# Three quarters of a recurrent branch moved from layer 1's mixer into layer 0's down projections

## What was changed

Layer 1's recurrent branch is now cut into 16 steps of 128 channels and 512 tokens, in the order of token blocks. Blocks 0 to 2 (12 steps) run in layer 0's MLP, beside the down projections of blocks 1 to 3; only block 3 (4 steps) stays in the mixer. The three last inputs of each convolution (halo) and the scan's last value are kept for each channel group. Each of the three down stages gets 4 gate projections ahead of it, 4 input projections after its first eighth, and 8 gate matmuls between later groups; two more weight tiles are loaded in each. The gated results wait in freed tiles of x and go to mixT by DMA after layer 0's MLP. In the attention sweep the steps of block 3 lie in the phase ahead of it and in head 0, and the projections of later heads are spread anew.

```diff
     def mlp_up(l, n):
+                    if l == 0 and n >= 2 and f < 3:
+                        pe.wait_ge(S["ii"], 4 * (n - 1))
...
+            GATE_AT = {0: (0, 0), 1: (0, 1), 4: (1, 0), 5: (1, 1), 8: (2, 0), 9: (2, 1), 16: (3, 0), 17: (3, 1)}
+
             def mlp_down(l, n):
+                lru = l == 0 and n >= 1
+                if lru:
+                    for c in range(4):
+                        lru_g(4 * (n - 1) + c)
+                after = 0
                 for hf in range(2):
                     for fg in range(4):
...
                             ins.then_inc(S["dn"], 1)
+                            if lru and (hf or fg):
+                                after += 1
+                                if after in GATE_AT:
+                                    c, which = GATE_AT[after]
+                                    lru_gate(4 * (n - 1) + c, which)
+                        if lru and hf == 0 and fg == 0:
+                            for c in range(4):
+                                lru_x(4 * (n - 1) + c)
+                            lru_gate(4 * (n - 1), 0)
...
+            def lru_gate(it, which):
+                pe.wait_ge(S["tailp"], 16 * 16)
+                pe.wait_ge(S["xcb"], it + 1)
+                if which:
+                    pe.wait_ge(S["rr"], it + 1)
+                e.matmul(x_bank(it)[:, :], lhsT=bd[:, which, it % 4, :], rhs=XCb, start=True, stop=True).then_inc(S["ri"], 1)
...
     # ScalarE, in the MLP of layer 0, between the up and the down part of a block
+                    if lru:
+                        for c in range(4):
+                            lru_g(i0 + c)
+                        lru_xh(i0)
+                        lru_r(i0)
+                        lru_i(i0)
+                        lru_xh(i0 + 1)
+                        lru_ln(i0)
+                        lru_root(i0)
+                        lru_r(i0 + 1)
+                        lru_i(i0 + 1)
+                        lru_xh(i0 + 2)
+                        lru_ln(i0 + 1)
+                        lru_root(i0 + 1)
+                        lru_r(i0 + 2)
+                        lru_i(i0 + 2)
+                        lru_xh(i0 + 3)
                     for t4 in range(4):
                         k = 16 * l + 4 * n + t4
...
+                    if lru:
+                        lru_ln(i0 + 2)
+                        lru_root(i0 + 2)
+                        lru_r(i0 + 3)
+                        lru_i(i0 + 3)
+                        lru_ln(i0 + 3)
+                        lru_root(i0 + 3)
...
     # VectorE, the same place
+                    if lru:
+                        lru_conv(i0)
+                        lru_in(i0)
+                        lru_conv(i0 + 1)
+                        lru_scan(i0)
+                        lru_in(i0 + 1)
+                        lru_conv(i0 + 2)
+                        lru_scan(i0 + 1)
+                        lru_in(i0 + 2)
                     for t4 in range(4):
                         weigh0(l, n, t4)
+                    if lru:
+                        lru_conv(i0 + 3)
+                        lru_scan(i0 + 2)
+                        lru_in(i0 + 3)
+                        lru_scan(i0 + 3)
...
     # TensorE, layer 1's mixer
-            for it in range(16):
+            for it in range(12, 16):
                 lru_g(it)
-                if it == 3:
-                    lru_x(0, 0)
-                if it == 7:
-                    lru_x(0, 1)
...
             for s in range(8):
                 for u in range(CU):
...
-                        if u == 9:
-                            lru_x(s + 2, 0)
-                        if u == 10:
-                            lru_x(s + 2, 1)
-                    if s < 7:
-                        if u == 4:
-                            lru_gate(s + 1, 0)
-                        if u == 6:
-                            lru_gate(s + 1, 1)
+                    if s == 0 and u in (0, 1):
+                        lru_gate(14, u)
+                    if s == 0 and u in (6, 9):
+                        lru_gate(15, (u - 6) // 3)
+                    if (s, u) in CA_P:
+                        ca_proj(*CA_P[s, u])
                     ca_pv(s, u)
...
     # SyncE, ahead of layer 1
+                    sp.wait_ge(S["dn"], 128)
+                    sp.wait_ge(S["mg"], 12)
+                    for b in range(3):
+                        e.dma_start(out=mixT[:, 4:8, blk(b)], in_=lru_out[b]).then_inc(S["mo"], 16)
```

More of the change, by code:

```diff
@@ L40 @@
 SLOT = (1, 0, 2, 3)
-L_OUT, L_UP, L_DN = {}, {}, {}
+L_OUT, L_UP, L_DN, L_G, L_X = {}, {}, {}, {}, {}
 for _l in range(2):
     if _l == 1:
-        LCV, LG, LCQ, LCK, LX = range(len(LOADS), len(LOADS) + 5)
-        LOADS += [CV_IN1 + _i for _i in (2, 3, 0, 1, 4)]
+        LCV, L_G[3], L_X[3], LCQ, LCK = range(len(LOADS), len(LOADS) + 5)
+        LOADS += [CV_IN1 + _i for _i in (2, 3, 4, 0, 1)]
     for _h in range(2):
@@ L54 @@
             for _f in range(4):
+                if _l == 0 and _n and _m == 0 and _f < 2:
+                    (L_G, L_X)[_f][_n - 1] = len(LOADS)
+                    LOADS.append(CV_IN1 + 3 + _f)
                 L_DN[_l, _n, _m, _f] = len(LOADS)
@@ L284, in build_program @@
-        kT2 = [car.take([T], BF16) for _ in range(2)]
-        XC = car.take([1024], F32)
-        stage = [car.take([T], F32) for _ in range(2)]
+        xz = x_tm[:, :, :].rearrange("p a b -> p (a b)").bitcast(BF16)
+        rel_f = x_tm[:, 6:8, :].rearrange("p a b -> p (a b)").rearrange("p (h b) -> p h b", h=8)
+        car = Carver(4096, xz, 4 * 4096)
+        XC = car.take([512], F32)
+        XCb = car.take([512], BF16)
+        RR = [car.take([512], F32) for _ in range(2)]
+        II = car.take([512], F32)
@@ L288, in v_ones, with gated @@
+        MM = car.take([512], F32)
+        den = Carver(2 * 4096, xz, 4 * 4096).take([T], F32)
+        lru_out = [Carver(t * 4096, xz, (t + 1) * 4096).take([4, 512], BF16) for t in (0, 4, 5)]
+        stage = [Carver(t * 4096, xz, (t + 2) * 4096).take([T], F32) for t in (4, 12)]
+        v2 = Carver(6 * 4096, xz, 12 * 4096).take([NT * 4, 3, 64], BF16)
+        kT2 = [Carver(t * 4096, xz, (t + 1) * 4096).take([T], BF16) for t in (14, 15)]
         def v_ones(kt, h):
             return v2[:, 4 * kt + h // 2, h % 2:h % 2 + 2, :].rearrange("p a b -> p (a b)")
+        def gated(it):
+            b, c = it // 4, it % 4
+            return lru_out[b][:, c, :] if b < 3 else mixT[:, 4 + c, blk(3)]
@@ L353, in build_program, with x_bank @@
         CA_END = [max(i for i, un in enumerate(CA_UNITS) if un[0] == nb) + 1 for nb in range(NB)]
-        LSTEPS = [(c, n) for c in range(4) for n in range(NB)]
-        def half(t):
-            return t // 2, slice(t % 2 * 1024, t % 2 * 1024 + 1024)
+        GBANK = (3, 1, 2, 0)
+        CA_P = {(0, 10): (1, 0, 0)}
+        for _u, _g in zip((1, 2, 3, 4, 6, 7, 9), ((1, 0, 1), (1, 1, 0), (1, 1, 1), (1, 2, 0), (1, 2, 1), (1, 3, 0), (1, 3, 1))):
+            CA_P[1, _u] = _g
+        for _s in range(2, 6):
+            for _i, _u in enumerate((1, 4, 6, 9)):
+                CA_P[_s, _u] = (_s // 2 + 1, 2 * (_s % 2) + _i // 2, _i % 2)
+        def x_bank(it):
+            return banks[GBANK[it % 4] if it < 12 else it % 2]
         def two(b):
@@ L377, in w_free @@
                 return S["cvp"], 16
-            if i == LG:
-                return S["cpv"], 6 * CU
+            for b in range(NB):
+                if i == L_G[b]:
+                    return S["gxg"], 4 * b + 4
+                if i == L_X[b]:
+                    return S["xp"], 4 * b + 4
             if i in (LCQ, LCK):
                 return S["cp"], 31 + (i - LCQ)
-            if i == LX:
-                return S["xp"], 16
             for (l, h), k in L_OUT.items():
@@ L416, in x_away @@
             def x_away(n):
-                for tt in range(max(X0, 4 * n), 4 * n + 4):
+                for tt in range(4 * n, 4 * n + 4):
                     sp.wait_ge(S["xu"], POST[0, 3] + tt + 1)
@@ L472, in sp_program @@
                 if l == 1:
-                    for i in (LCV, LG, LCQ, LCK):
+                    for i in (LCV, L_G[3], L_X[3], LCQ):
                         load(i)
@@ L476, in sp_program @@
                     norm_w(wpo, 1, 1, "wpo")
-                    for i in (LX, L_OUT[1, 0], L_OUT[1, 1]):
-                        load(i)
+                    sp.wait_ge(S["dn"], 128)
+                    sp.wait_ge(S["mg"], 12)
+                    for b in range(3):
+                        e.dma_start(out=mixT[:, 4:8, blk(b)], in_=lru_out[b]).then_inc(S["mo"], 16)
+                    load(LCK)
+                    sp.wait_ge(S["mo"], 16 * 3)
+                    e.dma_start(out=x_tm[:, 0, :], in_=xsp[tok(0), :]).then_inc(s_x0[0], 16)
+                    load(L_OUT[1, 0])
+                    load(L_OUT[1, 1])
+                    sp.wait_ge(S["mg"], 16)
+                    e.dma_start(out=x_tm[:, 1, :], in_=xsp[tok(1), :]).then_inc(s_x0[1], 16)
```

(198 more changed lines are left out.)

352 lines of the change are left out of this document (103 added, 249 removed).

## What the kernel has to compute

```python
def rglru_mixer(gate_in, x_in, conv_w, conv_b, w_a, b_a, w_x, b_x, lam):
    xc = causal_depthwise_conv(x_in, conv_w, width=4) + conv_b
    r = sigmoid(blockdiag(xc, w_a) + b_a)          # 8 blocks of 64 x 64
    i = sigmoid(blockdiag(xc, w_x) + b_x)
    log_a = LRU_C * r * log_sigmoid(lam)
    a = exp(log_a)
    b = sqrt(-expm1(2.0 * log_a)) * (i * xc)
    h = scan over time of h = a * h + b
    return h * gelu(gate_in)

for layer in range(2):
    h = rmsnorm(x, norm_w[layer, 0])
    # layer 0: gated linear attention and forgetting attention
    # layer 1: proj = h @ w_in_odd -> c_q, c_k, c_v, d_gate, d_in (512 columns each)
    #   out_c = chunk_rel_attention(c_q, c_k, c_v, rel_bias)    # 8 heads of 64
    #   out_d = rglru_mixer(d_gate, d_in, ...)
    mix = concatenate([...]) @ w_out
    x = x + rmsnorm(mix, norm_w[layer, 1])
    h = rmsnorm(x, norm_w[layer, 2])
    x = x + rmsnorm(square(relu(h @ w_up)) @ w_down, norm_w[layer, 3])
```

## The kernel as it stood

| what | us |
|---|---|
| median time | 1782.04 |
| the profiled execution's own time | 1780.62 |
| its span on the slowest core (the others 1769.9 to 1777.4) | 1779.1 |
| TensorE (PE) busy | 1617.2, 91% of the span |
| ScalarE (ACT) busy | 870.2, 49% |
| VectorE (DVE) busy | 797.4, 45% |
| GpSimd (POOL) busy | 94.9, 5% |

### Its profile

One profiled execution on the slowest core, in us unless ns is written; L12 is line 12 of the kernel. 1 busy time (PEld: TensorE's weight loads), 2 busy tenths in 40 slices (PEclk: granted clock), 3 DMA queues, 4 the chain that ended last, 5 costly groups with the idle time before them and its releaser, 6 DMA issues.

```text
span 1779.1 us, 25238 instructions; the slowest of 8 cores (1769.9 to 1779.1 us)
## 1 busy us (share of the span) xinstructions
PE 1617.2 (91%) x8244; PEld 765.2 (43%) x8408; DVE 797.4 (45%) x1066; ACT 870.2 (49%) x1630; POOL 94.9 (5%) x100
## 2 busy tenths in 40 slices
PE   4888799997999999999999987876899999999998
PEld 2444344443444444444444443433444444444443
DVE  4568745544841330523403355665684132241422
ACT  4656589996941340512405457668693132231321
POOL 0100000000002000000000101011000000000000
PEclk9999999999999999999999998987999999999999
DMA  9999999999999654453544000002514454454542
GB/s 276 112 120 105 156 110 108 108 164 180 123 217 208 183 178 158 156 208 142 190 146 133 18 1 0 1 1 95 186 52 154 160 195 151 172 178 162 190 165 96
DMA packets 81328, 242.73 MB, mean 136 GB/s; under 512 B 7713, under 2 KB 52018, under 8 KB 62642
## 3 DMA queue, kind: packets, MB, share of 16 engines
q1 hardware_dynamic: 32560, 186.72, 31.4%
q0 software_dynamic: 48448, 54.37, 26.2%
q10 hardware_dynamic: 194, 0.02, 0.0%
HBM read 272.87 MB, written 61.34 MB: 188 GB/s over the span
## 4 chain that ended last, share of the span: by engine, by line
PE 77%; ACT 8%; DVE 6%; issue 6%; DMA 3%; DVEq 0%; ACTq 0%; another core or an unknown queue 0%; SPq 0%
PE psum L931 25%; PE psum L900 22%; PE psum L874 4%; PE psum L836 3%; PE psum L1014 3%; PE psum L819 3%; PE psum L708 2%; PE psum L964 2%; PE psum L978 2%; PE psum L726 1%; ACT arena L1133 1%; PE psum L636 1%; PE psum L695 1%; PE psum L591 1%; PE psum L1061 1%
## 5 line engine op out<-in xcount | busy, mean ns | idle before, releaser
L900 PE MATMUL psum<-hT,wbuf 128*128 128x512 bf16 x2004 | 445.8, 381 | 4.5 <-DVE arena L1731 2.3
L931 PE MATMUL psum<-wbuf,mixT 128*128 128x512 bf16 x2007 | 441.0, 379 | 2.1
L931 PEld LDWEIGHTS psum<-wbuf,mixT 128*128 128x128 bf16 x2048 | 200.4, 98 | 241.6
L900 PEld LDWEIGHTS psum<-hT,wbuf 128*128 128x128 bf16 x2048 | 200.1, 98 | 240.5 <-issue 4.7
L1754 DVE TENSOR_TENSOR mixT<-ftmp 128x512 bf16<-128x512 f32 x256 | 176.3, 691 | 246.6 <-ACT ftmp L1352 246.6
L1352 ACT ACTIVATE ftmp<-psum 128x512 f32<-128x512 f32 x256 | 151.9, 597 | 262.5 <-PE psum L900 259.4
L1298 ACT ACTIVATE arena<-psum,ncum_p 128x512 bf16<-128x512 f32 (+1 forms) x320 | 171.5, 660 | 11.2 <-PE psum L821 7.2
L874 PE MATMUL psum<-wbuf,mixT 128*128 128x512 bf16 x498 | 117.6, 389 | 2.2 <-issue 1.6
L836 PE MATMUL psum<-arena,x_tm 128*128 128x512 bf16 (+3 forms) x310 | 107.3, 347 | 12.7 <-DVE arena L1670 5.7
L1369 ACT ACTIVATE arena<-psum 128x512 bf16<-128x512 f32 x32 | 19.1, 597 | 199.7 <-PE psum L931 199.7
L1739 DVE TENSOR_TENSOR arena<-psum,arena 128x512 f32<-128x512 f32 x32 | 22.1, 692 | 199.6 <-ACT arena L1369 199.6
(11 more groups left out here) (187 smaller groups left out, 1829.7 us busy)
## 6 DMA issues: line engine op xcount, KB each, us to landing
wbuf<-wsb SPq DMA_DIRECT2D x139, 1024.0 KB, 4.8
wsb<-w_up POOLq DMA_DIRECT2D x16, 1024.0 KB, 49.1
wsb<-w_dn POOLq DMA_DIRECT2D x16, 1024.0 KB, 58.5
x_tm<-x SPq DMA_DIRECT2D x28, 512.0 KB, 17.3
xsp<-x_tm SPq DMA_DIRECT2D x15, 512.0 KB, 9.0
x_tm<-xsp SPq DMA_DIRECT2D x15, 512.0 KB, 13.8
wsb<-w_in POOLq DMA_DIRECT2D x7, 1024.0 KB, 38.1
out<-x_tm POOLq DMA_DIRECT2D x12, 512.0 KB, 5.7
```

The costliest lines, as they stand in the source:

```text
L900: ins = e.matmul(banks[(2, 0, 1)[f % 3]][:, :], lhsT=wb(i)[:, c, tok(f % 4)], rhs=hT[:, c, blk(n)], start=(c == 0), stop=(c == 7))
L931: ins = e.matmul(banks[4 + t4][:, :], lhsT=uT[:, f, tok(t4)], rhs=wb(i)[:, f8, :], start=(fg == 0 and f8 == 0), stop=(fg == 3 and f8 == 7))
```

## Expected

TensorE was taken to bound the kernel before and after the move; 1782 us less 46 of mixer waits and clock plus 12 of new down-stage waits gave 1748 us, 8 times in 10 between 1729 and 1767.

## Timing with the edit

Run time went down by 0.79%.

| kernel | median of 20 runs, us | ratio to before, 95% interval |
|---|---|---|
| before | 1793.85 | |
| changed | 1778.58 | 0.9921 (0.9895 to 0.9948) |

The medians hold some disturbed runs, the ratio does not; 0.8% of the 1782 us of before is 14 us. The span of the profiled execution fell from 1779.1 to 1763.6 us on the slowest core, and from 1776.3 to 1763.6 us on core 6, on which the changed kernel is read here.

The account below looks back on a forecast made before the run.

Parts of the forecast that it names:

- The forecast gain of 34 us: Whole kernel: 1782 us less 46 saved in the mixer plus 12 paid in the down stages, 1748 us.
- What bounds the down stage: Layer 0's down stages: no room beside TensorE's own work, so about 47 us of moved work is paid in full.
- The two more weight tiles in each stage: Layer 0's down stages: the extra weight loads hide.
- The waits that leave the mixer: Layer 1's mixer: six of seven tanh waits go; 27 us waits, 15 clock, some 4 shorter LRU waits, 46 in all.
- the step that failed: Mixer: TensorE waits 31.3 us for the r gate's tanh, behind scan, product and table load; six of seven waits go.
- The waits for exponentials "mostly stay": Mixer: 19.6 us of softmax exponential waits mostly stay, since ScalarE sets the pace of the last two heads.
- The price in the down stages: Down stages: chain of about 8 us against 6.9 us of matmuls, some 1 us wait per step, 12 us in all.
- The strongest other way: Down stages: old stall, 4.5 us plus 2.5 us of clock at all 12 steps, 84 us against 46 saved; 1820 us.
- The table load of 1.28 us: Mixer, ScalarE: the r gate's tanh stands behind scan, product and a table load of 1.28 us.

## Afterwards

### Why the change gained 14 us instead of 34

The main cause of the gain is a part of the diff that the prediction passed over: the r gate's result got a second buffer. In the kernel before, the tanh of a step's r gate writes the buffer that the scan of the step before still reads, so ScalarE starts the table load and the tanh only behind that scan, and TensorE waits about 4.5 us for them in each of seven heads, 31.3 us in all. With a second buffer alone, and no work moved, the kernel before took 0.979 of its time (interval 0.9718 to 0.9861), and the seven waits fell to 8.5 us. With the work moved but one buffer, the kernel took 1.0001 of the time before (0.9965 to 1.0036). With both, which is the change, 0.9921 (0.9895 to 0.9948).

The move by itself only shifts the cost to another stage. With one buffer, layer 1's mixer became 31.3 us shorter beyond the 46.6 us of TensorE work that left it (313.4 - 235.5 - 46.6), and layer 0's part of the stretch became 32.2 us longer beyond it (364.6 - 285.8 - 46.6); waits for gate matmuls are 23.0 of these. The second buffer lowered the price from 32.2 to 20.1 us, and this is the gain. Where nothing was moved, the same buffer saved 30.1 us: from the second block's down stage in layer 0 to the output projection of layer 1, the kernel before with two buffers takes 569.2 us, the changed kernel 586.5, so on top of the buffer the move costs 17.3 us.

The forecast gain of 34 us was 46 us of waits and lowered clock that leave the mixer, less 12 us of new waits in the down stages. Measured in this stretch were 32.3 and 20.1 us. So the gain missed by 21.8 us, 13.7 in the first term and 8.1 in the second. Point by point:

**What bounds the down stage: right.** TensorE's own work fills it (55.3 of 55.6 us before), and the moved 46.6 us (forecast 47) are paid there in full: the down and up stages grew by 66.7 us. The two more weight tiles in each stage hide, as forecast: TensorE waits for no DMA there.

**The waits that leave the mixer: the term was too large.** The forecast was that 46 us of waits and lowered clock leave the mixer with the steps. The mixer became 78.9 us shorter, of which 46.6 are the moved work and 32.3 waits and clock. Most of the missing 13.7 us has a counterpart in the waits for exponentials, which rose by 11.4 us; the rest was not taken apart.

**Why those waits were there: the step that failed.** The forecast had the 31.3 us go because the steps leave the sweep. It saw that the tanh of the r gate stands behind a scan, and took this for part of a step's chain. Why a tanh should wait for a scan of the step before was not asked; it was the shared buffer. The mixer with every step still in it and two buffers takes 283.4 us, 30.0 less than before. When the steps then leave, it shrinks by 48.9 us more, hardly beyond the 46.6 of their own work, while the down stages become 20.1 us longer beyond it.

**The waits for exponentials "mostly stay": wrong.** They were forecast to stay near 19.6 us and rose to 31.0. Projections had stood in part of them: eight dummy matmuls put back at one such wait in each of five heads, 8.65 us of TensorE work, lowered these waits to 23.3 and 25.4 us on two cores and made the mixer 3.0 us shorter; the mean clock from the second head on rose from 0.95 to 0.99.

**The price in the down stages: the term was too small.** Forecast 12 us, 1 us for each of 12 steps; measured 20.1. The chain of a step takes 9.4 us, not 8: a convolution tap of 512 takes 0.82 us and not half of 1.28, and an exp and a copy on ScalarE lie in the chain too. Gate matmuls waited 15.0 us, 10.9 of them in six waits for a convolution, ahead of the second and the third step of each stage. With the gates six or seven groups of down matmuls apart those waits fell to 2.8 us, but 7.5 us of a new wait for VectorE came, and the down and up stages became only 5.3 us shorter. The other 5.1 us of the 20.1 are in part slower matmuls: behind one or two of the longest waits 8 or 9 matmuls in a row ran at the lower clock, 0.427 us apart and not 0.216, by estimate some 3.6 us on six cores and 1.8 us on the other two. What remains was not taken apart.

**The strongest other way**, the old stall of 4.5 us and its clock at all 12 steps, 84 us, did not come: the longest gate wait in a down stage was 2.9 us, and 2.9 us with one buffer as well, where these waits were 23.0 us in all.

The table load of 1.28 us was rightly placed in the chain. The Trainium skill, "ScalarE: Activation LUTs", section "What ACT_TABLE_LOAD costs", gives about 1283 ns for the load and adds about 1380 ns of drain for each switch of a set. The load agrees; the drain does not show here: with the second buffer in the kernel before the exponential ended at 1040.61 us, the load ran from 1040.63 to 1041.91, and the tanh began at 1041.92.

What stays open: halving the steps and moving them were not tried apart, so the 17.3 us are the price of both together.

### What to carry to other kernels

When a row says that an engine waits for an instruction, follow that instruction's own idle time to its releaser: if the releaser reads what the instruction is about to overwrite, the wait is a missing buffer, and a second one can take it away where it stands (here a second buffer of 4 KB per partition took 30 us out of the mixer, and moving three quarters of a branch without it gained nothing). Work moved out of a stage with waits into one without was paid at full price here, and waits that it had covered came to light (19.6 us became 31.0); before a move, ask what fills them afterwards. A diff that moves work often changes a buffer too; judge each part by itself.

### What the runs showed of the hardware that was not expected

More TensorE work made a stage shorter. In the sweep of the changed kernel a wait of 2.08 us for an exponential was followed by eight matmuls in 2.99 us instead of 1.89. From 1139.70 to 1143.40 us, right behind the wait, the granted clock is 0.54; during the wait and from 1143.40 us on it is 1.00. Five of the eight stand 0.427 us apart instead of 0.216, which is the lower of the clock's two levels, 1.2 GHz. With eight extra matmuls put in at one such wait in each of five heads, the mean granted clock from the second head on rose from 0.95 to 0.99, and the mixer took 3.0 us less. The Trainium skill, "TensorE: Matmul & The Clock Gate", section "Part 1: The HAM clock gate", says that the slow level is the default and that activity releases it; the trace agrees in that the clock was low behind a wait (0.54), came back to 1.00 while matmuls ran, and stayed higher where matmuls filled such waits (0.99).
